# Two modulation chunks made inside two norms, with a new order of the chunks, of the first split and of the first gather

## The chip, the cores and the metric

The kernel runs on one core of one Trainium2 chip. The metric is the device time of one execution in microseconds. It is read as the median of several runs. Beside the times there is one profiled execution, with a record for each instruction of the engines: TensorE (PE; its weight loads are PEld), VectorE (DVE), ScalarE (ACT), GpSimd (POOL), and SyncE (SP), which only issues transfers.

## The reference

Two transformer blocks follow each other on 256 tokens of width 1024, all in float32. The first has two layers. Each makes six modulation vectors from one conditioning vector `c`:

```
c_act = jax.nn.silu(c)
for l in range(DEPTH):
    mod = (c_act @ w_mod[l] + b_mod[l])[:, None, :]
    sh1, sc1, g1, sh2, sc2, g2 = jnp.split(mod, N_MOD, axis=-1)
    h = modulate(x, sh1, sc1)
    mix = hybrid_mixer(h, ...)      # attention and a linear recurrence, gated, then w_out
    x = x + g1 * mix
    h = modulate(x, sh2, sc2)
    ff = swiglu(h, ...) if l % 2 == 0 else moe_swiglu(h, ...)   # 8 experts, top 2
    x = x + g2 * ff
```

`modulate(x, shift, scale)` is `rms_norm(x) * (1 + scale) + shift`. A vector of 1024 is made in two chunks of 512 columns, so a layer has twelve chunks (v, c), with v the number of the vector in the order above and c the half. The second block (two layers of mixed attention, cross attention to a memory, and an MLP) is not touched.

## The kernel before, in words

Each engine has its own program, and semaphores join them. Activations stay in SBUF, transposed, as `hT` (8 tiles of 128 rows by 256 tokens). A float32 product is made of three products of rounded parts: ScalarE rounds a piece of weights or activations (`round_piece`, `round_h`, `round_weights`), VectorE subtracts to get the rest (`rest_of_piece`, `rest_of_h`, `rest_of_weights`), and TensorE multiplies hi*hi, hi*lo and lo*hi into one PSUM bank. A piece of the mixer's weights is half a tile of 1024 rows by 512 columns (1 MB); TensorE's work on one is 24 products of 128x512 or 48 of 128x256.

**Order on TensorE.** `Tiles` lists every PSUM tile in the order in which TensorE makes it and gives four rotating banks to them; a tile that is opened has to wait until the tile four places before it has been emptied. Products that accumulate longer (`acc`) use the other four banks. Layer 0 begins with the four chunks (0,0), (0,1), (1,0), (1,1) (`FIRST_MODS`: shift and scale of the first norm), each made by `mod_rows` (eight small products of w_mod columns with the activated `c`, spread over four groups of 32 columns) and `mod_columns` (sum over the groups, turned into columns); between the two, VectorE copies the rows out. The other chunks come one by one in the mixer: after the i-th product group, `modulation(l, i)` makes the rows of chunk i of `later_mods(l)` and the sums of chunk i-1. For the gates (v = 2 and 5) the sum is two 128x512 products, `part_sum` and the bias row. Layer 0 has 12 such chunks in this order: (3), (4), (2), (5) of layer 0, then (0), (1) of layer 1, two halves each; layer 1 has 8.

**The norms.** In `add_and_norm` VectorE adds the gated result in four parts (in the order `BY_HALF` or `BY_TILE`), ScalarE makes the sums of squares, VectorE scales (`norm_tile`), TensorE transposes (`turn`), and ScalarE and VectorE modulate the four banks and split the result. While these go on, TensorE runs identity products (`keep_busy`), whose results nobody reads.

**Weights.** `Stream` lists all transfers in the order in which SP issues them. Before each, SP waits until TensorE has made the last product that reads the place that is to be filled. The mixer's halves and the chunks' halves go round eight half slots in turn (slots 0 to 3); the weights of the feed-forward part go to whole slots in the fixed order `FFN_SLOTS = (2, 3, 0, 1, 4)`: gate, up, down of the first 512 columns, and so on. On ScalarE and VectorE the first feed-forward piece comes ahead of the norm:

```
if l == 0:
    round_weights(0)        # waits for ffn_gate 0 and ffn_up 0 to land
deviation_of_sum(xn, BY_HALF)
```

When the last product of the second half of the lru output (`yl`) is done, POOL begins to write zeros to `slot_rows` and `y_rows` in HBM, 22 blocks of 512 KB, for the experts.

**Routing.** After the norm of layer 1 VectorE picks the two largest logits, computes the weights of the two experts, the slot of each token, and `find_slots(0)`, which makes the one-hot matrix for the gather of expert 0 (`first_gather`, 32 records on TensorE). Then come the expert turns, each with 42 pieces of 2048 columns (21 slots of 2 MB). `rest_of_routing` (the extra turns for crowded experts, and the row indices) stands on VectorE behind the fourth piece.

## Time and profile before

| | |
|---|---|
| median of 3 runs | 2771.99 us (2771.17 to 2775.78) |
| profiled execution, its own time | 2776.03 us |
| span of the profile | 2774.3 us |
| busy: PE, PEld | 2706.7 us (98%), 2288.3 us (82%) |
| busy: DVE, ACT, POOL | 1974.7 us (71%), 1664.9 us (60%), 50.6 us (2%) |
| granted TensorE clock, mean | 0.991 |
| HBM read, written | 697.28 MB, 18.87 MB |

Busy times of TensorE overlap, since products are pipelined; a granted clock of 1.00 is 2.4 GHz and 0.50 is 1.2 GHz. In the timeline a row gives start, length, engine, line, operation, output and inputs, the number of records merged, and in brackets how long the engine sat idle before it and what ended that.

### The profile page before, as it was taken

The page shows a single profiled execution, that of the slowest core. Times are in us where ns is not written, and L with a number is a line of the kernel's source. Part 1 is how long each engine was busy: PE and PEld are TensorE (multiplying, and loading weights), DVE is VectorE, ACT ScalarE, POOL GpSimd, SP SyncE. Part 2 cuts the span into 40 slices and gives each one's busy share as a digit, 9 for nine tenths or more (in the row PEclk, how much of TensorE's full clock was granted, in tenths as well). Part 3 has the DMA queues.
Part 4 walks back from the last instruction along what each step waited for, and adds up shares of the span by engine and source line. Part 5 has one row for each costly group of instructions (what it writes and reads, how often), then busy time and mean ns, then how long its engine had stood idle before and what let it go on. Part 6 is the DMA issues. An engine that isn't in the chain of part 4 may idle for free. (4 is left out here: it accounts for less than half of the span.)

```text
span 2774.3 us, 38986 instructions
## 1 busy us (share of the span) xinstructions
PE 2706.7 (98%) x15472; PEld 2288.3 (82%) x15472; DVE 1974.7 (71%) x2069; ACT 1664.9 (60%) x1965; POOL 50.6 (2%) x75
## 2 busy tenths in 40 slices
PE   7999999999999999999999999999999999999998
PEld 5878999788978888888888888888768998867897
DVE  3666655585779989889898898986565555474555
ACT  3565444558457777777777777766444445354544
POOL 0000100000010000000000000011000000000000
PEclk8999999999999999999999999999999999999999
DMA  9847854775579999999999999986423553514452
GB/s 338 290 152 271 322 196 154 263 240 183 168 277 367 382 384 375 374 375 377 382 371 379 381 372 380 370 294 210 149 95 122 197 197 127 179 61 152 180 193 76
DMA packets 317755, 718.08 MB, mean 259 GB/s; under 512 B 7991, under 2 KB 26917, under 8 KB 317621
## 3 DMA queue, kind: packets, MB, share of 16 engines
q1 hardware_dynamic: 311488, 697.99, 69.4%
q0 software_dynamic: 5520, 18.02, 2.0%
q8 instruction: 97, 1.59, 0.2%
q14 instruction: 38, 0.30, 0.0%
q10 hardware_dynamic: 612, 0.18, 0.0%
HBM read 697.28 MB, written 18.87 MB: 258 GB/s over the span
## 5 line engine op out<-in xcount | busy, mean ns | idle before, releaser
L2727 DVE TENSOR_TENSOR ring_rest<-ring,weights_hi 128x2048 fp32r<-128x2048 f32 x270 | 607.8, 2285 | 11.3 <-ACT weights_hi L2059 9.1
L2059 ACT ACTIVATE weights_hi<-ring 128x2048 fp32r<-128x2048 f32 x270 | 516.5, 1915 | 131.4 <-PE ps L1792 75.2
L1790 PE MATMUL ps<-weights_hi,xg_hi 128*128 128x512 f32 x1008 | 402.3, 399 | 2.5 <-DVE ring_rest L2727 1.9
L1792 PE MATMUL ps<-weights_hi,xg_lo 128*128 128x512 f32 x1008 | 395.3, 392 | 0.0
L1791 PE MATMUL ps<-ring_rest,xg_hi 128*128 128x512 f32 x792 | 307.9, 389 | 0.0
L2059 ACT ACTIVATE arena<-ps 128x512 f32<-128x512 f32 (+6 forms) x307 | 157.4, 529 | 221.9 <-PE ps L1792 54.1
L1811 PE MATMUL ps<-weights_hi,hidden_split_moe 128*128 128x512 f32 x1008 | 283.1, 392 | 1.3 <-DVE hidden_split_moe L2727 1.3
L2727 DVE TENSOR_TENSOR ring_rest<-ring,mix_hi 128x2048 fp32r<-128x2048 f32 (+2 forms) x76 | 171.1, 2255 | 124.2 <-ACT mix_hi L2059 123.6
L2727 DVE TENSOR_TENSOR w_split<-ring,w_split 128x1024 fp32r<-128x1024 f32 x128 | 150.9, 1222 | 151.5 <-ACT w_split L2059 151.5
L2727 DVE TENSOR_TENSOR late_rest<-arena,weights_hi 128x2048 fp32r<-128x2048 f32 x108 | 244.7, 2286 | 5.4 <-ACT weights_hi L2059 4.1
L2059 ACT ACTIVATE weights_hi<-arena 128x2048 fp32r<-128x2048 f32 x108 | 207.0, 1917 | 63.4 <-PE ps L1792 33.6
L2059 ACT ACTIVATE arena<-arena 128x256 f32<-128x256 f32 (+5 forms) x309 | 152.4, 518 | 138.9 <-DVE arena L2727 60.0
L2059 ACT ACTIVATE w_split<-ring 128x1024 fp32r<-128x1024 f32 x128 | 128.4, 1052 | 176.3 <-PE ps L2011 110.2
L1792 PEld LDWEIGHTS ps<-weights_hi,xg_lo 128*128 128x128 f32 x1008 | 189.2, 188 | 43.9
L1811 PEld LDWEIGHTS ps<-weights_hi,hidden_split_moe 128*128 128x128 f32 x1008 | 187.8, 188 | 42.2 <-DVE late_rest L2727 1.5
L1790 PEld LDWEIGHTS ps<-weights_hi,xg_hi 128*128 128x128 f32 x1008 | 189.6, 188 | 38.9 <-issue 2.3
L2059 ACT ACTIVATE mix_hi<-ring 128x2048 fp32r<-128x2048 f32 (+2 forms) x76 | 142.9, 1885 | 80.3 <-PE ps L1352 24.0
L2011 PEld LDWEIGHTS ps<-hT_split,w_split 128*128 128x128 f32 x1536 | 179.1, 188 | 2.8 <-issue 0.6
L2020 PE MATMUL ps<-w_split,hidden_split 128*128 128x512 f32 x768 | 180.3, 391 | 0.0
L2011 PE MATMUL ps<-hT_split,w_split 128*128 128x256 f32 x1536 | 179.8, 277 | 0.2
L1791 PEld LDWEIGHTS ps<-ring_rest,xg_hi 128*128 128x128 f32 x792 | 148.9, 188 | 31.3
L2020 PEld LDWEIGHTS ps<-w_split,hidden_split 128*128 128x128 f32 x768 | 142.1, 188 | 29.1
(311 smaller groups left out, 5256.6 us busy)
## 6 DMA issues: line engine op xcount, KB each, us to landing
ring<-in_moe_w_gate_dram SPq DMA_DIRECT2D x54, 2048.0 KB, 10.0
ring<-in_moe_w_up_dram SPq DMA_DIRECT2D x45, 2048.0 KB, 9.9
ring<-in_moe_w_down_dram SPq DMA_DIRECT2D x36, 2048.0 KB, 9.5
ring<-in_mlp_w_dram SPq DMA_DIRECT2D x32, 2048.0 KB, 9.2
arena<-in_moe_w_down_dram SPq DMA_DIRECT2D x27, 2048.0 KB, 9.4
ring<-in_w_mod_dram SPq DMA_DIRECT2D x48, 1024.0 KB, 8.7
ring<-in_w_in_dram SPq DMA_DIRECT2D x48, 1024.0 KB, 5.7
arena<-in_moe_w_up_dram SPq DMA_DIRECT2D x18, 2048.0 KB, 10.3
```

The lines of the kernel that those rows point to most:

```text
L1790: pe.matmul(b, xg_hi[:, k, :], hi[:, i, :], start=(k == 0), stop=False)
L1791: pe.matmul(b, xg_hi[:, k, :], lo[:, i, :], start=False, stop=False)
L1792: mm = pe.matmul(b, xg_lo[:, k, :], hi[:, i, :], start=False, stop=(k == KD - 1))
L1811: mm = pe.matmul(acc(0, c), hidden_split_moe[:, sx, at:at + P], w[:, m, c * 512:(c + 1) * 512], start=(g == 0 and half == 0 and m == 0 and ...
L2011: mm = pe.matmul(b[:, i * T:(i + 1) * T], w[:, sw, k, i * P:(i + 1) * P], hT_split[:, sx, k, :], start=(k == 0 and q == 0), stop=(k == KD ...
L2020: return pe.matmul(acc(t, c), hidden_split[:, sx, j % 4, m * T + t * P:m * T + (t + 1) * P], w[:, sw, m, c * 512:(c + 1) * 512], start=(j ...
L2059: return act.activation(o, i, func, **kw)
L2727: return dve.tensor_tensor(o, a, b, op)
```

## The change

- `later_mods`: the chunks (0), (1) of layer 1 now come before (5) of layer 0.
- The last chunk of layer 0, (0, 5, 1), leaves the mixer. Its rows are made in the norm before the feed-forward part, its sums before the first `out` step. The first chunk of layer 1, (1, 3, 0), gets its rows in the norm that opens layer 1, and its sums where they were. In `Stream` the halves of the first stand behind the output projection's, those of the second ahead of the first `qkv` piece.
- Identity products in those two norms: 12 and 14 before, 3 and 3 now.
- Start: rows and sums of the four first chunks are interleaved differently, six identity products stand behind the wait for the scales, ScalarE and VectorE split the first piece of weights ahead of the activations' modulation, and POOL issues its small loads after the rows of the fourth chunk.
- Routing: the fills and the cast come ahead of the wait for the positions, the weights of the experts (`weigh_tokens`) behind the first piece, the second piece behind the tokens, and `rest_of_routing` behind the third turn. Identity products before the gather: 13 before, 2 now.

```
-    of = [(l, v) for v in (3, 4, 2, 5)] + [(1, v) for v in (0, 1) if l == 0]
+    of = [(l, v) for v in (3, 4, 2)] + [(1, v) for v in (0, 1) if l == 0] + [(l, 5)]
+ROWS_IN_NORM = {0: 11, 1: 0}
+def rows_at(l, i):
+    return [key for n, key in enumerate(later_mods(l)) if n == i != ROWS_IN_NORM[l]]
+def columns_at(l, i):
+    return [key for n, key in enumerate(later_mods(l)) if n == i - 1 and n != ROWS_IN_NORM[0]]
...
 class Stream
+            else:
+                self.mod_halves(later_mods(1)[ROWS_IN_NORM[1]])
             for c in range(3):
                 self.mix("qkv", l, c)
...
             for c in range(2):
                 self.mix("wo", l, c)
+            if l == 0:
+                self.mod_halves(later_mods(0)[ROWS_IN_NORM[0]])
             self.add(("hold", l), ("wo", l, TT - 1))
...
 POOL
+            pool.wait_ge(pe_done, value["mr", 0, *FIRST_MODS[3]])
             for i, name in enumerate(("rope_cos", "rope_sin")):
...
 TensorE
             keep_busy(acc(1, 1), 20)
-            first_modulation(0)
+            first_rows(0)
+            first_columns(0)
             turn("tr1", 0, xn, "xn_ready", 0)
-            first_modulation(1)
-            first_modulation(2)
+            first_rows(1)
+            first_rows(2)
+            first_columns(1)
...
-            first_modulation(3)
+            first_rows(3)
+            first_columns(2)
+            first_columns(3)
+            pe.wait_ge(sem("mod_ready"), 1)
+            keep_busy(acc(0, 0), 6)
...
-                    keep_busy(acc(0, 0), 14)
+                    keep_busy(acc(0, 0), 3)
+                    mod_rows(*later_mods(1)[ROWS_IN_NORM[1]])
...
-                keep_busy(acc(0, 0), 3 if l else 12)
+                keep_busy(acc(0, 0), 3)
+                if l == 0:
+                    mod_rows(*later_mods(0)[ROWS_IN_NORM[0]])
...
                     for n, (kind, j) in enumerate(steps_ffn):
+                        if (kind, j) == ("out", 0):
+                            mod_sums(*later_mods(0)[ROWS_IN_NORM[0]])
...
-            keep_busy(acc(0, 0), 13)
+            keep_busy(acc(0, 0), 2)
...
 ScalarE
-                if l:
-                    round_piece(0)
+                round_piece(0)
                 act.wait_ge(sem("mod_ready"), 2 * l + 1 if l == 0 else 3)
...
-                    if l == 0 and j == 0:
-                        round_piece(0)
                     round_h(j)
                     round_h(j + 1)
+                if l:
+                    copy_rows(later_mods(1)[ROWS_IN_NORM[1]])
                 round_piece(1)
...
                     round_weights(1)
+                    copy_rows(later_mods(0)[ROWS_IN_NORM[0]])
                     for n, (kind, j) in enumerate(steps_ffn):
...
 VectorE
-                if l:
-                    rest_of_piece(0)
+                rest_of_piece(0)
+                if l == 0:
+                    rest_of_h(0)
                 for j in (1, 3):
...
-                    if l == 0 and j == 1:
-                        rest_of_piece(0)
-                    rest_of_h(j - 1)
+                    if l or j > 1:
+                        rest_of_h(j - 1)
                     rest_of_h(j)
...
-            for p in range(2):
-                rest_of_weights_of(p, 0)
+            rest_of_weights_of(0, 0)
+            weigh_tokens()
             rest_of_tokens(bank(("first_gather", 1)), value["first_gather", 1], 0)
-            for p in range(2, 4):
+            for p in range(1, 4):
                 rest_of_weights_of(p, 0)
             dve.sem_inc(acc_emptied, 1)
-            rest_of_routing()
             rest_of_weights_of(4, 0)
-            expert_head(0)
+            expert_head(0, rest_of_routing)
```

## Rows read from the trace of the kernel before

**Rows 1.** The page's first part: busy us, share of the span, instructions.

```profile
PE 2706.7 (98%) x15472; PEld 2288.3 (82%) x15472; DVE 1974.7 (71%) x2069; ACT 1664.9 (60%) x1965; POOL 50.6 (2%) x75
```

**Rows 2.** Timeline of the start, 25 to 58 us: PE, DVE and ACT.

```profile
28.91 1.86 PE L1492 MATMUL ps<-arena 128*128 128x1 f32 x8 [0.81 <-DVE arena L2929]
...
37.52 0.17 DVE L2730 TENSOR_SCALAR arena<-arena 128x8 f32<-128x8 f32 x1
...
38.64 1.91 ACT L2059 ACTIVATE mix_hi<-ring 128x2048 fp32r<-128x2048 f32 x1
...
40.58 2.29 DVE L2727 TENSOR_TENSOR ring_rest<-ring,mix_hi 128x2048 fp32r<-128x2048 f32 x1 [1.83 <-ACT mix_hi L2059]
...
43.62 0.76 PE L1371 MATMUL ps<-mix_hi,hT_hi 128*128 128x512 f32 x1 [6.33 <-DVE hT_lo L2727]
...
47.48 2.29 DVE L2727 TENSOR_TENSOR ring_rest<-ring,mix_hi 128x2048 fp32r<-128x2048 f32 x1 [1.11 <-ACT mix_hi L2059]
...
57.16 1.06 PE L1485 MATMUL ps<-ring,arena 128*32 128x512 f32 x8
```

**Rows 3.** Windows, PE alone: stretch, us, busy (records), granted clock, DMA share, GB/s.

```profile
43.00:48.00 5.00, 4.38 (x10) 0.50 1.05 387
49.00:52.00 3.00, 3.00 (x14) 1.00 0.82 302
```

**Rows 4.** Timeline of one row chunk and one gate sum in the mixer.

```profile
126.50 1.92 PE L1485 MATMUL ps<-ring,arena 128*32 128x512 f32 x16
...
128.36 1.12 PE L1507 MATMUL ps<-arena 128*128 128x512 f32 x2
...
130.47 1.78 PE L1628 MATMUL ps<-arena,ring 128*128 128x256 f32 x7
```

**Rows 5.** Timeline of the norm before the feed-forward part, layer 0.

```profile
305.66 1.06 ACT L2059 ACTIVATE w_in_ffn<-ring 128x1024 fp32r<-128x1024 f32 x1 [2.54 <-DMA ring<-in_ffn_w_up_dram]
305.69 0.37 SPq L1096 DMA_DIRECT2D ring<-in_ffn_w_down_dram  x1
...
307.90 0.68 DVE L2727 TENSOR_TENSOR arena<-ps,arena 128x512 f32<-128x512 f32 x1
...
316.48 1.95 PE L1282 MATMUL ps<-arena 128*128 128x128 f32 x16
...
317.41 0.69 DVE L2727 TENSOR_TENSOR arena<-arena 128x512 f32<-128x512 f32 x1
...
324.51 0.36 PE L1702 MATMUL ps<-hT_hi_ffn,w_in_ffn 128*128 128x256 f32 x1 [0.72 <-issue]
```

**Rows 6.** DMA issues in windows 293:295, 300:310, 316:318: KB each, us to landing.

```profile
ring<-in_ffn_w_up_dram SPq DMA_DIRECT2D x1, 2048.0 KB, 11.8
...
ring<-in_ffn_w_down_dram SPq DMA_DIRECT2D x1, 2048.0 KB, 14.4
...
ring<-in_ffn_w_gate_dram SPq DMA_DIRECT2D x1, 2048.0 KB, 19.5
```

**Rows 7.** Timeline of the norm that opens layer 1: PE.

```profile
509.28 3.29 PE L1282 MATMUL ps<-arena 128*128 128x128 f32 x28
...
519.77 0.51 PE L1371 MATMUL ps<-mix_hi,hT_hi 128*128 128x512 f32 x1 [0.66 <-DVE ring_rest L2727]
```

**Rows 8.** Timeline of the routing and the first expert products.

```profile
790.26 5.89 PE L1282 MATMUL ps<-arena 128*128 128x128 f32 x26
...
791.59 0.35 DVE L2730 TENSOR_SCALAR arena<-arena 128x128 f32<-128x128 f32 x2
...
795.95 3.90 PE L1774 MATMUL ps<-arena 128*128 128x128 f32 x32
...
802.00 0.47 PE L1790 MATMUL ps<-weights_hi,xg_hi 128*128 128x512 f32 x1 [0.59 <-DVE xg_lo L2727]
...
815.11 0.47 PE L1790 MATMUL ps<-weights_hi,xg_hi 128*128 128x512 f32 x1 [1.88 <-DVE ring_rest L2727]
```

More of the change, by code:

```diff
@@ L261, in __init__ @@
                 self.transposes("tr1", l)
+                self.add(("mr", *later_mods(1)[ROWS_IN_NORM[1]]), "act")
             for c in range(3):
@@ L297, in __init__ @@
             if l == 0:
+                last_rows = later_mods(0)[ROWS_IN_NORM[0]]
+                self.add(("mr", *last_rows), "act")
                 for kind, j in ffn_steps():
+                    if (kind, j) == ("out", 0):
+                        self.add(("mf", *last_rows), "act")
                     if (kind, j) == ("out", FT // 2 - 1):
@@ L354, in __init__, with first_modulation @@
             self.hidden("mlp", (l,), FF2 // P // 2)
-    def first_modulation(self, v, c):
-        self.add(("mr", 0, v, c), "acc")
-        self.add(("mc", 0, v, c), "acc")
+    def first_modulation(self, what, i):
+        self.add((what, 0, *FIRST_MODS[i]), "acc")
     def product(self, name, l, c):
@@ L368, in modulation @@
     def modulation(self, l, i):
-        chunks = later_mods(l)
-        if i < len(chunks):
-            self.add(("mr", *chunks[i]), "act")
-        if 1 <= i <= len(chunks):
-            self.add(("mf", *chunks[i - 1]), "act")
+        for key in rows_at(l, i):
+            self.add(("mr", *key), "act")
+        for key in columns_at(l, i):
+            self.add(("mf", *key), "act")
     def hidden(self, name, at, n):
@@ L548, in mod, with mod_halves @@
     def mod(self, l, i):
-        chunks = later_mods(l)
-        if i < len(chunks):
-            for half in range(2):
-                self.add(("mod", *chunks[i], half), ("mr", *chunks[i]))
+        for key in rows_at(l, i):
+            self.mod_halves(key)
+    def mod_halves(self, key):
+        for half in range(2):
+            self.add(("mod", *key, half), ("mr", *key))
     def mix(self, name, l, c):
@@ L1496, in modulation, with mod_sums @@
             def modulation(l, i):
-                chunks = later_mods(l)
-                if i < len(chunks):
-                    mod_rows(*chunks[i])
-                if 1 <= i <= len(chunks):
-                    layer, v, c = chunks[i - 1]
-                    wait_emptied(pe, ("mr", layer, v, c))
-                    b = open_bank(("mf", layer, v, c))
-                    if v in (2, 5):
-                        pe.wait_ge(sem("gates_landed"), 32 * (l + 1))
-                        pe.matmul(b, part_sum, row_part, start=True, stop=False)
-                        done(pe.matmul(b, ones_row, gb[0:1, v // 3, c * 512:(c + 1) * 512], start=False, stop=True))
-                    else:
-                        done(mod_columns(b, row_part, 4))
+                for key in rows_at(l, i):
+                    mod_rows(*key)
+                for key in columns_at(l, i):
+                    mod_sums(*key)
+            def mod_sums(layer, v, c):
+                wait_emptied(pe, ("mr", layer, v, c))
+                b = open_bank(("mf", layer, v, c))
+                if v in (2, 5):
+                    pe.wait_ge(sem("gates_landed"), 32 * (layer + 1))
+                    pe.matmul(b, part_sum, row_part, start=True, stop=False)
+                    done(pe.matmul(b, ones_row, gb[0:1, v // 3, c * 512:(c + 1) * 512], start=False, stop=True))
+                else:
+                    done(mod_columns(b, row_part, 4))
             memory_uses = [0]
@@ L2442, in _ @@
                             round_weights(n + 2)
+                        if (kind, j) == ("out", 0):
+                            keep_sums(later_mods(0)[ROWS_IN_NORM[0]])
                         if kind == "in":
@@ L3221, in _ @@
             ts(gap[:, 2:4], gap[:, 0:2], -1.0, ALU.mult).then_inc(sem("top_gap"), 1)
-            dve.wait_ge(sem("top_weights"), 1)
-            for t in range(TT):
-                link(ts(w2[:, t], w2[:, t], gap[:, 4 + t:5 + t], ALU.mult))
-                link(stt(comb[:, t, 0:EXPERTS], w1[:, t], gap[:, 6 + t:7 + t], w2[:, t], ALU.mult, ALU.add))
+            dve.memset(place, -1.0)
+            dve.memset(slot_weight, 0.0)
+            dve.memset(to_tokens, 0.0).then_inc(sem("to_tokens_ready"), 1)
+            dve.wait_ge(sem("route_constants"), 3)
+            link(dve.tensor_copy(slot_index, slot_index.bitcast(I32)))
             b = full(dve, ("pos",))
             pos = b[:, 0:2 * EXPERTS].rearrange("p (t e) -> p t e", t=TT)
-            dve.memset(place, -1.0)
             dve.tensor_copy(n_tokens, b[:, 2 * EXPERTS:3 * EXPERTS])
@@ L3253, in _, with weigh_tokens @@
             tokens_hot(0)
+            def weigh_tokens():
+                dve.wait_ge(sem("top_weights"), 1)
+                for t in range(TT):
+                    link(ts(w2[:, t], w2[:, t], gap[:, 4 + t:5 + t], ALU.mult))
+                    link(stt(comb[:, t, 0:EXPERTS], w1[:, t], gap[:, 6 + t:7 + t], w2[:, t], ALU.mult, ALU.add))
             def rest_of_routing():
@@ L3360, in expert_head @@
                         rest_of_hidden(at[0] + 1, 0, 512, e)
+                        if at[0] == 2 and after_third_turn:
+                            after_third_turn()
                     else:
```

60 lines of the change are left out of this document (33 added, 27 removed).

## The prediction

> **What bounds the kernel now.** I read the page's busy times first. TensorE is busy for 98% of the span, and none of the other engines is near that [rows 1]. The reader is to see that only what stands on TensorE's path counts, and that a saving can only come from TensorE work taken away, or from one of the few gaps and slow-clock stretches. Then the list of TensorE's waits: the longest is the 6.33 us before the first product of layer 0 [rows 2]. After these two I read the timeline at the four places that the diff touches: the start, the norm before the feed-forward part of layer 0, the norm that opens layer 1, and the routing with the first gather. The expert turns behind them run with no wait of TensorE on a transfer, so I let a shift made earlier stand to the end.
>
> **The row products.** A chunk in the stream costs from 126.50 to 128.36, so 1.86 us, and a gate sum (two wide products) from 128.36 to 130.47, so 2.1 us [rows 4]. The change takes two row chunks out of the stream (2 x 1.86) and puts them where identity products stood. One gate sum moves from the mixer of layer 0 into the feed-forward part: nothing in the end, but TensorE reaches the end of that mixer 1.86 + 2.1 = 3.96 us earlier and pays 2.1 back later.
>
> **Start.** The bias add that frees the scales ends at 37.69 [rows 2]; call it M. Before, ScalarE rounds the first piece after M (38.64), VectorE subtracts at 40.58 (2.29 us), and the first product starts at 43.62, M + 5.9. Now the rounding is done before M, but VectorE's subtraction still stands behind the bias add in its program: 2.3 us, then 0.7 for the first activation pair, so the first product is at about M + 3.1. That is not the whole answer, because what ends the wait next is the second piece: its VectorE step starts at 47.48 and ends at 49.77 (M + 12.1). With the new order I count ScalarE and VectorE alternating over the four pairs (1.0 for a scaling, 0.65 for a rounding, 0.7 for a subtraction) and get the second piece ready at M + 11.3. TensorE then needs 24 products of 0.23 (14 records in 3 us at the full clock [rows 3]), 5.5 us: it ends at M + 16.8, where before the modulation chunk behind it starts at 57.16 (M + 19.5). Gain 2.7. The clock hardly matters to this: it was 0.50 from 43 to 48 and 1.00 from 49 [rows 3]; the first 24 products at 0.43 (10 records in the 4.38 us busy) until a rise as far behind the first of them as in the trace (between 48 and 49) end at M + 11.2 as well. M itself comes earlier by the wait of 0.81 before the third column sums [rows 2], which now lie behind the fourth row chunk, and perhaps by the small loads of POOL, now issued later: 1.0, between 0 and 2. The six identity products lie in the 3.1 us wait; their POOL and DMA issues move behind no queue that is needed before 60 us. Start: -3.7 us, between -1.5 and -5.2.
>
> **Norm before the feed-forward part of layer 0.** By itself the edit is free: between the last transpose and the first product at 324.51 there are 3.5 us [rows 5], filled by identity products; three of them and the 1.86 us chunk fit, though the chunk has to wait for ScalarE to empty the first of the four transposed banks. ScalarE's copy of the rows (0.6 us) stands behind its rounding of the second piece, and nobody waits for it. The removed chunk is worth 1.86.
>
> But the weights' stream pays. The two halves of the moved chunk now stand behind the output projection's, and the feed-forward slots are fixed numbers (2, 3, 0, 1, 4) while the halves go round eight places. I counted the places by hand. Before, the last eight are yl 4 to 7, wo 0 to 3. Now they are yl 2 to 5, wo 6, 7, 0, 1, and the chunk 2, 3. So slot 3, the first w_up, was freed at the end of yl (293.8) and is now freed by the first half of the output projection, which is what w_down waits for before, at 305.69 [rows 5]. Less 3.96, that is 301.7. How long does it take? In this stretch POOL writes 22 blank blocks. Before, w_up took 11.8 us, w_down 14.4 and the next gate 19.5 [rows 6]. I take 14.4, because it is the transfer issued at the same place among those writes: w_up lands at 316.1. ScalarE's rounding of it stands in front of the sums of squares, and VectorE's subtraction in front of the additions: in the trace that landing is already the last thing waited for (2.54 us, at 305.66), and VectorE's first addition follows 2.24 us behind it, at 307.90 [rows 5]. Now the additions begin at 318.4. Four additions at 1.32 us each (a product with the gate, 0.68, and an addition, 0.69) end at 323.7; before, the last ended at 318.1 (317.41 and 0.69), and the first product followed 6.4 later [rows 5]. That gives 330.1. TensorE, which ends the projection at 312.5 and has eight identity products (1.95 us, the row at 316.48), then stands idle for about 10 us, so I expect the lower clock of the two (0.50, as after the idle stretch at 38 to 43) for the transposes, which take 2 us longer: 332.2, against 324.5, so +7.7; with the gate sum paid back, +9.8. Next late: the second gate load, now behind the chunk's read on SP and so at about 332, with w_up behind it in the queue; they are wanted 22 us after the first product, and I count them as hidden. If they aren't, it is the 19.5 row that says by how much. Layer 0: +9.8. With 11.8 for the landing and no clock loss +5.1; with 19.5, +14.9.
>
> The Trainium skill (DMA: Bandwidth & Descriptors, Queues, rings and completion order) says that each DMA engine takes turns between the queues that have work, a packet at a time. By that rule w_up shares the engines evenly with the blank writes wherever it stands among them, so it would land in the 11.8 us of the first one, and the sum would be 2.6 us smaller. The rows of 14.4 and 19.5 for later places speak against an even share [rows 6].
>
> **Norm that opens layer 1.** Here the stream's places don't hurt: all four halves are freed together, before the last two steps of the feed-forward part. The 28 records of identity products run from 509.28 [rows 7]; six of them and the chunk fit before the first product at 513.36. ScalarE's copy (0.6) now stands in front of its rounding of the second piece, and TensorE already waits 0.66 for that piece at 519.77 [rows 7], so 0.6 comes back. -1.86 + 0.6 = -1.25, between -1.9 and 0 (a clock drop would eat it).
>
> **Routing and first gather.** VectorE has the slots at 791.94 (a row of 0.35 at 791.59), but TensorE is still in 13 identity products at the lower clock, 0.45 each (5.89 for 26 records), from 790.26, and starts the gather at 795.95 [rows 8]. With two, and with the fills and the cast moved ahead of the wait, the gather starts at 791.4. It takes 3.90 at the full clock. If the clock rises when it rose before, at about 796, 4.7 us at half speed do 2.35 of it, and it ends at 797.6 instead of 799.8: -2.2. The first expert product moves from 802.00 to 799.8. The second piece's subtraction now stands behind the tokens': +0.2. The rest of the routing (4.5 us of VectorE from 808.17) leaves the place where TensorE then waits 1.88, at 815.11 [rows 8]; it goes behind the third turn, where VectorE is several pieces ahead. That lead is its cover; without it the 1.9 comes back there. The scatter of rows on POOL then starts some 40 us later, and SP's first load of the second turn waits for it, but a turn is 42 pieces of 12 products, 2.75 us each, and SP runs seven slots of two pieces ahead: 800 + 115 - 38 = 877, after the scatter. Sum -3.9, between -0.5 (no clock rise, no lead) and -6.2 (full clock from the start).
>
> **Sum.** -3.7 + 9.8 - 1.25 - 3.9 = +1.0 us. The profiled execution took 2776.03 for its span of 2774.3; the median of the three runs is 2771.99, 4 us below. The forecast for it is 2773.
>
> **The rivals.**
> (A) The late w_up costs nothing: it lands before the additions need it, or the places in the ring are not as I count. For it: the DMA queue of SP is otherwise empty then. Against: it would have to land 4 us after its issue, and no row of this stretch is under 11. Then layer 0 gives -1.86, and the sum is -10.7: 2761.
> (B) Slower: the landing of w_up takes 19.5, as the next gate's did, because more of the blank writes are still queued. One mechanism, one place; price 5.1 more, sum +6.1: 2778. It turns the sign from 18.9 us on. For it: the row of 19.5. Against: that transfer ran beside a third.
> (C) The row chunks don't fit into the waits: the bank isn't empty in time, or the clock is low, and both stay on TensorE's path. +3.7: sum +4.7, 2777. Against: 3.5 us of room in the one, 4 in the other.
>
> **How the numbers follow.** A measurement of this kernel can tell about 0.2%, 5.5 us, from no change: 2766.5 to 2777.5. Forecast 0.58, (A) 0.19, (B) 0.17, (C) 0.06. The forecast's own range is 2766 to 2780, from the ends of the four parts taken together at random. Range: down to (A), 2762, up past (B), 2779.5; some 2 in 10 stay outside. Faster: (A) and a tenth of the forecast, and a little for gains at both ends, 0.31. Slower: most of (B), half of (C) and a tenth of the forecast, 0.23. The same: 0.46.
>
> **What would show it.** In the profile after: w_up of the first block issued at about 298 (301.7 less the start's gain) instead of 293.80, landing some 14 us later; ScalarE's wait for it grown from 2.5 to more than 8 us; TensorE idle for about 10 us before the transposes of that norm, and a granted clock near 0.5 just after; first feed-forward product at about 328 to 329. The first product of layer 0 at 39 to 40. The gather starting within a microsecond after the slots are found, and no wait of 1.9 us behind the first expert products. The prediction is wrong if w_up lands before the output projection ends, if VectorE falls behind at the third turn, or if the clock falls at one of the places where identity products were taken out.

## The result and the profile after

Before, the median was 2774.5 us (22 runs); with the change it is 2779.36 us (22 runs, 2774.07 to 2785.80). The ratio is 1.0017, with a 95% interval of 1.0010 to 1.0024: under the 0.2% that the prediction set itself as the least that counts, though the interval lies above 1, so the kernel is a little slower, by 4.9 us. The forecast was 2773, its range 2762 to 2779.5; the median lies 0.14 us inside its upper end. The profiled execution took 2782.76 us for a span of 2781.0 us.

TensorE's share of the span fell a little (98% in [rows 1]):

```profile
PE 2705.4 (97%) x15422; PEld 2286.9 (82%) x15422; DVE 1973.0 (71%) x2069; ACT 1665.8 (60%) x1965; POOL 51.8 (2%) x75
```

**The start** is shorter, as forecast. The timeline of the changed kernel (start, duration, engine, line, operation; in square brackets the idle time before it and what ended it):

```profile
36.22 2.93 PE L1309 MATMUL ps<-arena 128*128 128x128 f32 x12 [0.46 <-DVE arena L2783]
...
36.24 2.28 DVE L2780 TENSOR_TENSOR ring_rest<-ring,mix_hi 128x2048 fp32r<-128x2048 f32 x1
...
39.26 0.77 PE L1398 MATMUL ps<-mix_hi,hT_hi 128*128 128x512 f32 x1
...
47.17 0.51 PE L1398 MATMUL ps<-mix_hi,hT_hi 128*128 128x512 f32 x1 [1.30 <-DVE ring_rest L2780]
...
52.90 1.49 PE L1512 MATMUL ps<-ring,arena 128*32 128x512 f32 x12
```

VectorE's subtraction of the first piece begins at 36.24, behind the bias add, and the first product comes at 39.26 instead of 43.62 [rows 2]; the identity products from 36.22 lie in between. The chunk behind the second piece starts at 52.90 instead of 57.16.

**The second gate stage of layer 0**, which the prediction did not look at, has a longer wait of TensorE. The timeline and, below it, windows of two microseconds (length, TensorE's busy time and records, granted clock, DMA share, GB/s):

```profile
190.65 1.91 ACT L2102 ACTIVATE mix_hi<-ring 128x2048 fp32r<-128x2048 f32 x1 [4.89 <-DMA ring<-in_w_in_dram]
...
193.10 5.19 PE L1667 MATMUL ps<-arena,ring 128*128 128x256 f32 x15 [3.30 <-ACT arena L2102]
```

```profile
190.00:192.00 2.00, 0.00 (x0) 1.00 1.02 363
192.00:194.00 2.00, 0.90 (x3) 0.89 1.04 387
194.00:196.00 2.00, 2.00 (x6) 0.50 0.57 218
196.00:198.00 2.00, 2.00 (x9) 0.76 0.03 12
```

ScalarE stands in front of a transfer until 190.65, only then empties banks, and TensorE goes on at 193.10 after 3.30 us (before, this wait was 1.73 us, up to 197.03). Behind it the clock is at 0.50 (1.2 GHz) for about 3.4 us.

**The norm before the feed-forward part** holds the loss. The timeline, and TensorE's windows where it goes on:

```profile
300.51 0.37 SPq L1122 DMA_DIRECT2D ring<-in_ffn_w_up_dram  x1
...
320.06 1.06 ACT L2102 ACTIVATE w_in_ffn<-ring 128x1024 fp32r<-128x1024 f32 x1 [17.48 <-DMA ring<-in_ffn_w_up_dram]
...
321.15 1.22 DVE L2780 TENSOR_TENSOR w_in_ffn<-ring,w_in_ffn 128x1024 fp32r<-128x1024 f32 x1 [17.24 <-ACT w_in_ffn L2102]
322.29 0.68 DVE L2780 TENSOR_TENSOR arena<-ps,arena 128x512 f32<-128x512 f32 x1
...
328.60 3.68 PE L1325 MATMUL ps<-arena 128*128 128x128 f32 x16 [15.35 <-DVE arena L2783]
...
333.49 1.92 PE L1512 MATMUL ps<-ring,arena 128*32 128x512 f32 x16
...
335.34 0.39 PE L1745 MATMUL ps<-hT_hi_ffn,w_in_ffn 128*128 128x256 f32 x1
```

```profile
328.00:330.00 2.00, 1.40 (x7) 0.50 1.03 420
330.00:332.00 2.00, 2.00 (x11) 0.50 1.03 422
```

The first w_up is issued at 300.51, not at 293.80, and ScalarE gets it at 320.06 after 17.48 us of waiting (2.54 in [rows 5]). VectorE's additions, which stood at 307.90 to 318.1 before, run from 322.29 on (1.33 us apart, the fourth ends at 327.7), the transposes begin at 328.60 behind 15.35 us in which TensorE did nothing, at the lower clock, and the first feed-forward product is at 335.34 instead of 324.51. The DMA view of 300 to 320 us says what the queues moved (packets, MB, share of the engines; then KB and microseconds to landing): q1 carries SP's loads, q0 POOL's blank rows, which got 2.6 times the bytes.

```profile
q0 software_dynamic: 1640, 5.99, 73.3%
q1 hardware_dynamic: 1107, 2.32, 29.7%
...
ring<-in_ffn_w_up_dram SPq DMA_DIRECT2D x1, 2048.0 KB, 19.5
```

The same view inside that stretch, from 306 to 318 us, and below it from 310 to 318 us in the kernel before, where w_down is under way:

```profile
q0 software_dynamic: 875, 3.19, 65.0%
q1 hardware_dynamic: 876, 1.79, 38.3%
```

```profile
q1 hardware_dynamic: 436, 1.79, 54.2%
q0 software_dynamic: 434, 1.58, 48.3%
```

In both the two queues send the same number of packets, one for one. But a packet of w_up holds 2.0 kB (1.79 MB in 876), one of w_down 4.1 kB (1.79 MB in 436), and one of the blank rows 3.6 kB. So w_up gets 0.149 MB per us beside the writes and w_down 0.224.

**The norm that opens layer 1** and **the gather**, first the timeline of each, then the list of TensorE's waits from 800 to 850 us (total, times, longest):

```profile
523.33 1.92 PE L1512 MATMUL ps<-ring,arena 128*32 128x512 f32 x16 [0.23 <-ACT arena L2102]
...
526.35 0.47 PE L1398 MATMUL ps<-mix_hi,hT_hi 128*128 128x512 f32 x1 [1.09 <-DVE hT_lo L2780]
...
533.23 0.50 PE L1398 MATMUL ps<-mix_hi,hT_hi 128*128 128x512 f32 x1 [1.14 <-DVE ring_rest L2780]
```

```profile
805.52 0.29 DVE L2783 TENSOR_SCALAR to_tokens_hot<-arena 128x256 fp32r<-128x256 f32 x1
...
805.66 4.92 PE L1817 MATMUL ps<-arena 128*128 128x128 f32 x32
...
812.80 0.47 PE L1833 MATMUL ps<-weights_hi,xg_hi 128*128 128x512 f32 x1 [0.66 <-DVE xg_lo L2780]
```

```profile
PE ps L1854 <- DVE hidden_split_moe L2780: 1.1, 1, 1.1
PE ps L1833 <- DVE xg_lo L2780: 0.7, 1, 0.7
```

The chunk fits in front of the first product (526.35; 513.36 before, so +12.99 by then), and the wait for the second piece grew from 0.66 [rows 7] to 1.14. The one-hot matrix for the gather (`to_tokens_hot`) is made at 805.52 and the gather follows at once (before, that row stands at 791.85 and the gather at 795.95, 4.1 us apart). In the list of TensorE's waits behind it the 1.88 us of [rows 8] is missing, and so is a second wait that the kernel before has a little later and that the prediction did not count:

```profile
822.23 0.66 PE L1830 MATMUL ps<-arena 128*128 128x128 f32 x4 [1.37 <-DVE arena L2727]
```

### The profile page after: what moved, and what is told of

Read it like the earlier page. It is cut to its first block and busy times, and to the rows that moved or that the text cites. A ratio compares the mean times of both kernels' runs of the same rounds, so it can differ in the third digit from the quotient of the medians.

```text
span 2781.0 us, 38887 instructions
## 1 busy us (share of the span) xinstructions
PE 2705.4 (97%) x15422; PEld 2286.9 (82%) x15422; DVE 1973.0 (71%) x2069; ACT 1665.8 (60%) x1965; POOL 51.8 (2%) x75
```

## The experiments

The theory was: the gains of start, layer 1 and gather are real and stand to the end; the moved chunk of layer 0 delays the first w_up, whose landing is stretched by the blank rows that POOL writes at the same time. The rivals were that the earlier start is to blame, that w_up is slow by its place alone, and that a part of the difference is chance between executions. All ratios are against the kernel before, run on the same chip in the same session.

**Layer-0 part taken back.** The core of the edit:

```diff
-    of = [(l, v) for v in (3, 4, 2)] + [(1, v) for v in (0, 1) if l == 0] + [(l, 5)]
+    of = [(l, v) for v in (3, 4, 2, 5)] + [(1, v) for v in (0, 1) if l == 0]
-ROWS_IN_NORM = {0: 11, 1: 0}
+ROWS_IN_NORM = {0: None, 1: 0}
-                keep_busy(acc(0, 0), 3)
+                keep_busy(acc(0, 0), 3 if l else 12)
```

> The changed kernel with the layer-0 part taken back: chunk order, the last chunk's rows and its gate sum, and the twelve identity products before the feed-forward part are as in the kernel before; the start, the chunk of layer 1 and the gather stay changed. Theory 1 (the moved chunk makes the first w_up late): w_up is issued at the end of yl again, at about 289.5 (293.80 less the 4.3 that the start gives), the first feed-forward product is at 320 instead of 335.3, and the time is 4.3 (start) + 1.6 (layer 1's chunk) + 5.6 (gather) below before: about 2763, ratio 0.996. Theory 2 (the late landing comes from the earlier start, which moves the writes of blank rows onto other loads): the first feed-forward product stays near 335 and the time near 2779, ratio 1.002.

Measured: 2765.92 us, ratio 0.9979 (0.9965 to 0.9993), so 6 to 7 us below before and some 11 below the changed kernel.

The timeline, at ScalarE's rounding of the first w_up and at the first feed-forward product:

```profile
300.12 1.06 ACT L2092 ACTIVATE w_in_ffn<-ring 128x1024 fp32r<-128x1024 f32 x1 [2.58 <-DMA ring<-in_ffn_w_up_dram]
...
318.93 0.36 PE L1735 MATMUL ps<-hT_hi_ffn,w_in_ffn 128*128 128x256 f32 x1 [0.72 <-issue]
```

w_up was issued at 288.21, ScalarE had it at 300.12, and the first feed-forward product is at 318.93. Theory 1 holds in its events; theory 2 (the start) falls. The time is short of the expected ratio of 0.996, which lies outside the interval, so a part of the gain seen in the profiles is not in this median.

**Layer-0 part alone**, on the kernel before (`ROWS_IN_NORM = {0: 11, 1: None}`, start, layer 1 and gather undone):

> The kernel before with the layer-0 part alone: chunk order, last chunk's rows in the norm, its gate sum in the feed-forward part. Theory 1: w_up is issued at about 305, lands 19 us later, and the first feed-forward product is 14 to 15 us later than before, at about 339; with the gate sum 2.1 the time is +16: 2790, ratio 1.006. Theory 2 (the early start is to blame): first feed-forward product about where it was, 324 to 326, time between 2773 and 2777, ratio 1.000.

Measured: 2789.99 us, ratio 1.0052 (1.0036 to 1.0069), as theory 1 has it, with 1.006 inside the interval.

The same timeline places:

```profile
303.60 0.37 SPq L1116 DMA_DIRECT2D ring<-in_ffn_w_up_dram  x1
...
323.59 1.06 ACT L2085 ACTIVATE w_in_ffn<-ring 128x1024 fp32r<-128x1024 f32 x1 [18.06 <-DMA ring<-in_ffn_w_up_dram]
...
332.12 3.68 PE L1318 MATMUL ps<-arena 128*128 128x128 f32 x16 [15.78 <-DVE arena L2767]
...
338.58 0.36 PE L1728 MATMUL ps<-hT_hi_ffn,w_in_ffn 128*128 128x256 f32 x1 [0.21 <-issue]
```

19.99 us from issue to ScalarE's rounding, without any of the start's shift.

**Blank rows later, in one burst**, in the changed kernel:

```diff
-                    pool.wait_ge(pe_done, value["yl", 0, 3])
+                    pool.wait_ge(pe_done, value["ffn", 2])
                     link(pool.memset(blank, 0.0))
```

> The changed kernel with the 22 blank-row writes issued after the third hidden block of the feed-forward part instead of at the end of yl. Theory 1a (the landing of w_up is stretched by the blank writes): w_up is issued at about 300.5 as before but lands some 7 us later instead of 19.5, before the output projection ends at 311.3; the additions then end 1.7 us behind the projection, the first feed-forward product is at about 319.5 to 321, and the time falls by 14 to 16 from the changed kernel's: about 2764, ratio 0.9965. Theory 1b (the landing is slow by itself, behind the loads on its own queue): it still takes over 14 us and the time stays within 5 us of 2779.

Measured: 2776.98 us, ratio 1.0002 (0.9990 to 1.0015): 0.15 points better than the changed kernel, not the 0.5 expected.

The timeline of this kernel, and the windows of its TensorE in the feed-forward part:

```profile
300.14 0.37 SPq L1122 DMA_DIRECT2D ring<-in_ffn_w_up_dram  x1
...
308.96 1.06 ACT L2102 ACTIVATE w_in_ffn<-ring 128x1024 fp32r<-128x1024 f32 x1 [10.54 <-DMA ring<-in_ffn_w_up_dram]
...
317.50 3.31 PE L1325 MATMUL ps<-arena 128*128 128x128 f32 x16 [4.63 <-DVE arena L2783]
...
323.95 0.36 PE L1745 MATMUL ps<-hT_hi_ffn,w_in_ffn 128*128 128x256 f32 x1 [0.62 <-issue]
```

```profile
384.00:388.00 4.00, 2.35 (x11) 1.00 1.04 417
388.00:392.00 4.00, 0.00 (x0) 0.57 1.03 418
392.00:396.00 4.00, 2.99 (x14) 0.50 1.04 396
```

The first half of theory 1a is right: w_up lands 8.8 us after its issue, not 19.5. The first feed-forward product is 11.4 us earlier, at 323.95, not at 319.5 to 321: even at 8.8 us, a load issued at 300.14 is there at 308.96, and the additions that follow end so late that TensorE still waits 4.63 us before the transposes. The second half is what the expectation had left out: the burst now stands among the feed-forward loads, makes a w_up late there, and TensorE stops for 6.7 us at 386 to 393 and runs at 0.50 afterwards. From the first feed-forward product to the chunk in layer 1's norm it is 197.6 us, against 188.0 in the changed kernel. The cost of the burst had moved, not gone.

**Blank rows spread** over hidden blocks 2 to 12, two writes each:

```diff
                     for e in range(TURNS):
+                        pool.wait_ge(pe_done, value["ffn", 1 + e])
```

> The changed kernel with the 22 blank-row writes spread over the feed-forward part, two of them behind each of hidden blocks 2 to 12. With the writes in one burst behind the third block the first feed-forward product was at 323.95 instead of 335.34, but TensorE then waited 6.7 us for feed-forward weights at about 385 and ran at the lower clock behind that. Theory 1a (it is the burst that takes the loads' share, wherever it stands): spread out, w_up still lands under 9 us after its issue, no wait of over 1 us for weights is left in the feed-forward part, and the time is 11 below the changed kernel's: about 2768, ratio 0.998 against before. Theory 1b (the weights of that part need the bandwidth, so that any write there costs as much): the time stays between 2775 and 2780.

Measured: 2767.3 us, ratio 0.9977 (0.9966 to 0.9988): theory 1a, and some 11 us below the changed kernel with all of its parts kept.

The timeline at the issue of w_up and its rounding:

```profile
300.26 0.37 SPq L1122 DMA_DIRECT2D ring<-in_ffn_w_up_dram  x1
...
308.13 1.06 ACT L2103 ACTIVATE w_in_ffn<-ring 128x1024 fp32r<-128x1024 f32 x1 [9.51 <-DMA ring<-in_ffn_w_up_dram]
```

w_up is there after 7.9 us, no wait of over 1 us is left in the feed-forward part, and the same stretch takes 188.9 us.

**Start alone.** The orders of plan, TensorE, ScalarE, VectorE and POOL of the start as in the diff, all else as before.

> The kernel before with the start alone changed (order of the rows and column sums, rounding and subtraction of the first piece ahead of the activation pairs, POOL's small loads later, six identity products). Theory 1 (the start's 4.3 us stand to the end, since nothing behind it has a fixed time): the modulation chunk behind the second piece starts at about 52.9 instead of 57.16, the first feed-forward product at about 320 instead of 324.5, the first expert product at about 798 instead of 802.0; time about 4.3 below before, ratio 0.9985. Theory 2 (a shift is given back at the next transfer, as a part of it was in the changed kernel's gate stage): under 2 us are left at the first expert product, ratio 0.9995 to 1.000.

Measured: 2771.41 us, ratio 0.9984 (0.9970 to 0.9998). The chunk starts at 53.28 and the first feed-forward product at 320.56 (-3.9), as theory 1 has it. In its one profile the first expert product is nevertheless at 802.66, later than before. There is no wait to blame: the feed-forward products themselves came slower, all through that part, at a granted clock of 1.00 (below). The median, over executions, keeps the gain.

**Chunk of layer 1 alone** (`ROWS_IN_NORM = {0: None, 1: 0}`, three identity products for fourteen, start and gather undone).

> The kernel before with the chunk of layer 1 alone moved into the norm that opens that layer. Theory 1 (the chunk fits and the 1.6 us that the changed kernel's layer 1 lost again between 670 and 787 were chance): from the first product of layer 1 to the end of its output projection the kernel is 1.3 to 1.9 us shorter than before, if its products begin every 0.1134 us in the last long stretch of the mixer (as in before), and 0 if every 0.1178. Theory 2 (the loss belongs to the moved chunk): no gain whatever the spacing. The time itself can't tell 1.6 us: ratio 0.999 to 1.0005.

Measured: 2770.09 us, ratio 0.9986 (0.9974 to 0.9999). From the first feed-forward product to the last modulation chunk of layer 1 it is 331.54 us, against 333.14 before: 1.6 us for the chunk. It is 331.54 to 331.57 in three more kernels with the chunk moved and layer 0 as before (a fourth, at 337.37, ran its feed-forward part slower, of which more below), and 333.11 with the gather alone changed. The rest up to the router products is 122.73 against 122.28, although its last long stretch ran at the wider spacing, which costs 1.8 us; but here the granted clock did not fall behind the 2.5 us wait ahead of the ya products, as it did in before. Theory 2 falls; the size expected in theory 1 held in the part up to that stretch, not in the sum.

**Gather alone** (order of VectorE's routing, two identity products for thirteen).

> The kernel before with the routing and gather part alone changed. Theory 1: the gather starts at about 792.5 instead of 795.95, the first expert product is at about 799.8 instead of 802.0, the wait of 1.88 behind it is gone, and the expert turns run 5.6 us early: ratio 0.998. Theory 2 (it was the lower clock falling and rising at other moments in the changed kernel that gave it): with the clock as in before, the first expert product is within 1 us of 802.0 and only the 1.88 is gained: ratio 0.9993.

Measured: 2768.99 us, ratio 0.9991 (0.9980 to 1.0001): not told from no change by itself. Its profile has theory 1's events, in size too. The first expert product is at 799.95 (-2.05). From there to the first product with the hidden activations it is 24.01 us against 27.52: the waits of 1.88 and 1.37 are gone. The second of these steps is the same in every profile, 27.51 or 27.52 in the four of the old order and 24.00 or 24.01 in the ten of the new one, so 3.5 us are won there. The first varies: from the router products to the first expert product it is 22.07 us in before and 17.44, 20.44 and 20.45 in three other profiles of the old order, 15.9 to 19.9 in the ten of the new one. The means are 20.1 and 18.0, so 2.1, but the two ranges overlap, and four profiles are few. Together that is 5.6, of which the 3.5 is shown.

**The changed kernel once more:**

> The changed kernel once more, unchanged, for a second trace of it. In the first one TensorE waited 3.30 us at 193.10 in the second gate stage of layer 0 and ran at the lower clock behind it, and its 256-column products began every 0.1178 us in some stretches and every 0.1133 us in others, at a granted clock of 1.00 in both; the stretches are not the same ones as in the kernel before. Theory A (this is fixed by the program): the same wait and the same spacing in the same stretches. Theory B (chance of an execution): the spacing changes in other stretches, and the difference between two profiles of one kernel is as large as the 1.6 us that the layer-1 mixer lost between 670 and 787.

One execution: 2780.06 us, span 2778.3. The wait in the gate stage was there again (3.0 us) but without the lower clock; the spacing was another one in several stretches. In the same last stretch of layer 1's mixer, for example, the windows of the first profile and of this one read:

```profile
740.00:760.00 20.00, 20.00 (x172) 1.00 0.48 169
```

```profile
740.00:760.00 20.00, 20.00 (x179) 1.00 0.46 158
```

Same program, same clock, TensorE always busy: 172 records in 20 us in the one, 179 in the other. So both theories hold a part: the wait belongs to the order, the spacing to the execution. The same stretch is what cost the changed kernel's first profile 1.58 us between its last chunk at 669 and the router products at 793; here it is -0.1.

**Two waits filled with identity products**, on the kernel with spread writes:

```diff
                         if d == 0:
                             pe.wait_ge(sem("xc_ready"), KD * l + b + 1)
+                        elif l == 0 and b == 4:
+                            keep_busy(acc(0, 0), 14)
...
+                if l:
+                    keep_busy(acc(0, 0), 12)
                 pe.wait_ge(sem("attn_split_ready"), l + 1)
```

> The changed kernel with the blank-row writes spread over the feed-forward part, and two waits of TensorE half filled with identity products: 14 of them ahead of the fifth block of the second gate stage of layer 0 (a wait of 2.9 to 3.3 us there, with the granted clock at 0.5 behind it in two of three profiles) and 12 ahead of the ya products of layer 1 (a wait of 2.50 in every profile, clock 0.51 to 0.78 behind it). Theory 1 (an idle stretch of over 2.5 us brings the lower clock, and identity products prevent it): the clock stays at 1.00 in both places; the waits shrink to about 1.5 and 1.1; 1.7 us are won at each, and the time is 2 to 3.5 below the 2767.3 of the kernel that only spreads the writes: 2764 to 2765, ratio 0.9967. Theory 2 (the clock falls there anyway, or the identity products stand in front of work that was ready): no change, ratio 0.9977.

Measured: 2771.38 us, ratio 0.9988 (0.9974 to 1.0003): no gain; if anything 3 us worse than without them (0.9977), with overlapping intervals. Why it is not better is open: the profiled execution, at 2763.42 us, was the fastest of its twelve, and the slower ones left no profile. The one filler did its work: no wait ahead of the ya products, and the clock at 1.00. The other was misplaced by this study. The wait of 2.86 us is ahead of the third block (8 records are 2 blocks, as each product leaves two), so the identity products stood behind it, at the lower clock for the first 1.8 us: 28 records in 4.16 us of work for nothing.

**Fillers without the layer-0 part**: the one at ya, and nine identity products instead of three ahead of the router products.

> The changed kernel without its layer-0 part, with 12 identity products ahead of the ya products of layer 1, and nine instead of three between the transposes and the router products of layer 1. Router products take 3.8 to 5.7 us in the profiles, as the clock falls before or within them. Theory 1 (the clock falls because TensorE does little there: filling 0.7 of the 0.93 us wait keeps it up for longer): the router products take about 3.6, the first expert product comes 1 to 2 us earlier behind them than the mean of 18.6, and with 1.7 for the ya place the time is 3 below the 2765.9 of the kernel without the layer-0 part: 2763, ratio 0.9965. Theory 2 (the fall is set by what stands ahead of the norm): only the 1.7: 2764.

Measured: 2764.01 us, ratio 0.9962 (0.9948 to 0.9975). The wait at ya and its clock loss are gone. Router to first expert product took 17.4 us and the router products 3.64 us, where profiles without a filler there have 15.9 to 22.1 and, at best, 3.71: the router's filler is not shown to do anything.

**Without the layer-0 part, writes spread:**

> The changed kernel without its layer-0 part, and with the blank-row writes spread over the feed-forward part. Here w_up is issued at the end of yl and its landing is not waited for by TensorE. Theory 1 (the writes cost only where a late weight is waited for): the first feed-forward product stays at 318.9, and the time at about 2766, ratio 0.998. Theory 2 (the writes slow other work also): the first feed-forward product comes over 1 us earlier and the time is 2 or more below.

Measured: 2762.46 us, ratio 0.9956 (0.9943 to 0.9970). The interval just overlaps that of the kernel without spreading (0.9979, 0.9965 to 0.9993). Its one profile, taken of the slowest of its six executions (2770.53 us), has the first feed-forward product 269.2 us behind the first chunk, against 266.6 there (the clock fell in its gate stage), so theory 2's earlier product is not seen, and where a gain in the median would come from stays open.

**All that helped**, with the gate-stage filler at its right place (6 products at `b == 2`):

> The changed kernel without its layer-0 part, with the blank-row writes spread over the feed-forward part, 12 identity products ahead of the ya products of layer 1, nine instead of three ahead of the router products, and 6 identity products ahead of the third block (not the fifth, where the earlier ones stood behind the wait) of the second gate stage of layer 0. Theory 1 (each part is worth what the profiles showed of it): start 4.8, layer-1 chunk 1.6, gather 4.0, ya 2.4, router and gate stage up to 1 each: 12 to 15 below before, about 2761, ratio 0.995. Theory 2 (the two spacings of the 256-column products decide more than the edits): the median stays between 2762.5 and 2766, where the two kernels with a part of this each are, ratio 0.996 to 0.997.

Measured: 2762.39 us, ratio 0.9951 (0.9936 to 0.9966): 13.5 us faster than before and 18 faster than the change, but no further than the two kernels with a part of it. Of the fillers, this profile shows the wait in the gate stage down to 0.4 us and none ahead of ya. The waits that are left in layer 1 and the routing (total, times, longest):

```profile
PE ps L1567 <- DVE arena L3136: 1.2, 1, 1.2
...
PE ps L1393 <- DVE ring_rest L2772: 1.1, 1, 1.1
...
PE ps L1828 <- DVE xg_lo L2772: 0.7, 1, 0.7
```

## Why the prediction came out as it did

The class was right, with a chance of 0.46 given to it, and the median lay within the range, 0.14 us from its edge. It is 6.4 us above the forecast. Of these, 2.5 us are not the change's: the forecast was reckoned from 2771.99, the median of three runs, and the kernel before has 2774.5 over 22. The other 3.9 us are the difference between the forecast +1.0 and the measured +4.9. Behind them stands a miss of 6 us in layer 0, and it was luck that the other parts gave more than forecast and hid a part of it. By profiles and runs:

| part | predicted | measured |
|---|---|---|
| start | -3.7 | -4.3 in the profile; -4.9 as mean of ten profiles with it (52.2) over four without (57.1) |
| layer 0, gate sum included | +9.8 | 13.7 + 2.1 = +15.8 alone; 13.4 + 2.1 to 15.1 + 2.1 in the two profiles of the change |
| norm of layer 1 | -1.25 | -1.6 |
| routing, gather | -3.9 | -2.1 - 3.5 = -5.6 (the 2.1 is not told from its scatter) |
| sum | +1.0 | +3.7, with -4.9 for the start; medians +4.9, between +2.8 and +6.7 |

(The 13.7 is the way from the first chunk to the first feed-forward product, 281.03 us with the layer-0 part alone against 267.35 before.) The three parts without layer 0 add to -12.1 by profiles, but the kernel that has only these is 1.9 to 9.7 us below before by its interval. What is lost there is open.

**Start: right.** First product at M + 3.1: 39.26, with M at 36.16; the chunk behind the second piece is at M + 16.7, where the sum had 16.8; the bounds held. Of M itself 1.5 us came off and not 1.0. The gain is still there at 320 us.

**Layer 0: right mechanism, landing mis-sized.** Counting the places of the ring gave what happened: w_up behind the first half of the output projection, ScalarE's and VectorE's wait grown past 8 us (17.48 and 17.24), TensorE idle before the transposes, clock 0.50 there. The term that was mis-sized is "I take 14.4, because it is the transfer issued at the same place among those writes". It took 19.5. With the layer-0 part alone, the 6.0 us are made up of 1.5 for a later issue of w_up (the gate stage, below), 5.6 for its way to ScalarE's rounding (19.99 for 14.4), and -1.1 for the way from there to the first product (15.0 for 16.1).

The traces show what makes it 14.4 in one case and 19.5 in the other. The place was in fact the same: w_down was issued 10.6 us behind the first of the writes in the kernel before, w_up 9.7 us behind it in the changed one. Two things add up. First, while the writes are under way nothing of a new load moves for some 4 us: w_up is issued at 300.51 and its first full packet starts at 304.67, w_down's in the kernel before 3.8 us behind the issue; with the writes away it is 1.0 us (301.17 for an issue at 300.14). Second, the queues then take turns one packet for one (875 and 876 from 306 to 318, 434 and 436 in the kernel before from 310 to 318), and w_up comes in 1024 packets of 2048 bytes, w_down in 512 of 4096. At 73 packets per us the one needs 14.0 us, at 54.5 the other 9.4. So an estimate from these rows is 18.2 and 13.2, with 19.5 and 14.4 measured; their difference is 5.0, with 5.1 measured. The next gate load of the kernel before, at 19.5, has packets of 2048 bytes too, and it was the row to take. Packet sizes can be read off the DMA view of the kernel before, from 310 to 318 and from 322 to 334.

The prediction also tested a rule of the Trainium skill (DMA: Bandwidth & Descriptors, Queues, rings and completion order), that the engines alternate between queues by packets, and took it to mean equal shares and 11.8 us. The trace agrees with the turns, if a packet of the trace is what the rule calls one, which no run here shows. It does not agree with equal shares: from 306 to 318 equal numbers of packets are 1.79 and 3.19 MB, since the packets differ in size. From 300 to 320 it is 1107 and 1640 packets, 2.32 and 5.99 MB, because that stretch takes in the 4 us in which w_up does not move.

**"One gate sum moves ... nothing in the end": wrong by 1.2 to 1.5.** What was moved out of the mixer was cover. ScalarE stands in front of a w_in transfer in the second gate stage, and the chunk ahead of it is now followed by a column sum of 1.05 us and not by a gate sum of 2.1. So TensorE reaches the wait 4.74 us behind that chunk and not 5.96. Its wait was 1.7 to 1.9 us in the seven profiles of the old order and 2.9 to 3.3 in the six of the new one. Moreover, the clock fell behind it in four of the six (not in the repeat and not with the layer-0 part alone), and in one of the seven. It costs 1.7 us when it does. In the changed kernel's profile that is 1.6 + 1.7 us, and so w_up was issued at 300.51 and not at "about 298".

**Layer 1: right.** The chunk fits; 1.6 for 1.25. The profile pair showed 0, which was the spacing of the products in another stretch and not the edit.

**Gather: right in its events, too small in size.** The sum counted the wait of 1.88 and not the one of 1.37 at 822.23, where TensorE waits for VectorE again; both are gone in all ten profiles with the new order. No wait came back at the third turn, so VectorE's lead covered the routing moved there.

**Rivals.** (A) falls: nothing landed early enough. Neither does it with the writes gone: TensorE still waits 3.7 to 4.6 us. So of the 15.4 us of idle time, 11 to 12 belong to the writes and 4 to the late place. (B) came true in its time, but its reason, more writes still queued, isn't what the traces show: the packets of w_up are half as large as those of w_down. (C) falls: both chunks ran in the waits (333.49 and 523.33, each at its 1.9 us).

Even with the writes spread and the contention gone, the first feed-forward product comes 269.5 us behind the first chunk, against 267.4 before, and the gate sum's 2.1 still has to be paid after it. The chunk of layer 0 gains nothing at its new place; by the medians with spread writes it costs some 6 us (0.9977 with it, 0.9956 without it, the intervals overlapping).

## What to carry to other kernels

A piece of work moved off the critical engine also moves its transfer, and every transfer that shares its ring: write down which buffer frees each later load, and look for what else the DMA queues carry at that time. A burst of background writes should be spread over a stretch with bandwidth to spare; moved as a burst, it only makes another load late. Where a load has to run beside such writes, take its time from a row of a load with the same packet size: here the queues took turns by packets, so a load with packets of 2 kB got two thirds of what one with 4 kB got. And when work is taken out of a stretch, a later wait on some other engine's transfer can take it back; follow each microsecond saved to the end through every wait on its way.

## What the hardware showed that was not expected

**Two spacings at one granted clock.** TensorE's 256-column products begin every 0.1134 or every 0.1178 us (mean over a stretch of successive ones), in each long stretch close to the one or the other. As far as seen it changes where other work or a wait lies between two runs of such products, and it differs between executions of one program. The granted clock reads 1.00 in both. In the kernel with the start alone changed the whole feed-forward part ran at the wider one:

```profile
370.00:390.00 20.00, 20.00 (x149) 1.00 0.74 271
390.00:410.00 20.00, 20.00 (x149) 1.00 0.31 106
```

(The kernel before has 154 and 155 records in these two windows. Some records are missing from a trace, so one window can mislead: from 350 to 370 it is 145 there and 148 here. The length of the stretch does not.) It took 206.8 us from the first feed-forward product to the first chunk of layer 1, against 201.0. The 512-column products of the expert turns are at 0.229 us in all profiles looked at. Such a stretch changes a profile by 2 to 6 us with no wait to see, as much as most parts of this change; comparing two single profiles, compare records per window and the lengths of the same stretch in other profiles before believing in a lost microsecond. What sets it is open.

**The lower clock does not always come behind the same wait.** Behind a wait of 2.5 us ahead of the ya products it was at 0.50 in nine of eleven profiles without a filler there, in none of the three with one; behind the gate stage's wait as told above. Whenever it fell in these two places it stayed low for 3.4 us, so 1.7 us are lost. In the routing it stayed low for over 13 us in both profiles of the pair (from 782.7 to 796.2 before), and for two stretches of 3.4 us in the kernel with the router's filler.
